# A streaming encoder step in fp32 on eight cores: the later weight blocks loaded as 2 MB pairs with 16 KB rows, and GpSimd's first constants loaded later

**Profile.** One profiled execution on the slowest core, in us unless ns is written; L12 is line 12 of the kernel. 1 busy time (PEld: TensorE's weight loads), 2 busy tenths in 40 slices (PEclk: granted clock), 3 DMA queues, 4 the chain that ended last, 5 costly groups with the idle time before them and its releaser, 6 DMA issues. The chain is left out here.

```text
span 910.5 us, 11505 instructions; the slowest of 8 cores (905.9 to 910.5 us)
## 1 busy us (share of the span) xinstructions
PE 877.0 (96%) x4665; PEld 730.0 (80%) x4665; DVE 678.0 (74%) x502; ACT 585.2 (64%) x515; POOL 26.9 (3%) x44
## 2 busy tenths in 40 slices
PE   8999999999999999999999999999999898899977
PEld 7999999999998777788888778888878786677755
DVE  5754554554556658798888798888789998999887
ACT  4644343343344586677777586776577786898775
POOL 1000000000000004000000000000000000000000
PEclk9999999999999999999999999999999999999999
DMA  8999965554554895999999999999999999999992
GB/s 252 336 339 336 301 223 188 186 186 149 187 189 170 217 318 193 315 341 336 340 340 335 337 334 336 333 335 341 340 334 337 339 333 330 337 337 340 335 314 87
DMA packets 39779, 262.99 MB, mean 289 GB/s; under 512 B 4704, under 2 KB 5104, under 8 KB 9104
## 3 DMA queue, kind: packets, MB, share of 16 engines
q1 hardware_dynamic: 38336, 257.53, 84.0%
q0 software_dynamic: 1392, 4.74, 2.2%
HBM read 260.55 MB, written 1.70 MB: 288 GB/s over the span
## 5 line engine op out<-in xcount | busy, mean ns | idle before, releaser
L733 DVE TENSOR_TENSOR wlo_sb<-raw_sb,whi_sb 128x2048 fp32r<-128x2048 f32 x239 | 543.9, 2294 | 175.8 <-ACT whi_sb L429 174.8
L429 ACT ACTIVATE whi_sb<-raw_sb 128x2048 fp32r<-128x2048 f32 x240 | 454.4, 1908 | 182.6 <-PE bank L1161 90.8
L1159 PE MATMUL bank<-whi_sb,xhi_sb 128*128 128x512 f32 x360 | 145.1, 403 | 2.0 <-DVE xlo_sb L782 0.9
L1160 PE MATMUL bank<-wlo_sb,xhi_sb 128*128 128x512 f32 x360 | 142.4, 396 | 0.0
L1161 PE MATMUL bank<-whi_sb,xlo_sb 128*128 128x512 f32 x360 | 142.2, 395 | 0.0
L1265 PE MATMUL bank<-xhi_sb,whi_sb 128*128 128x256 f32 x480 | 135.1, 281 | 2.1 <-DVE wlo_sb L733 2.1
L1266 PE MATMUL bank<-xlo_sb,whi_sb 128*128 128x256 f32 x480 | 134.8, 281 | 0.0
L1267 PE MATMUL bank<-xhi_sb,wlo_sb 128*128 128x256 f32 x480 | 134.7, 281 | 0.0
L1265 PEld LDWEIGHTS bank<-xhi_sb,whi_sb 128*128 128x128 f32 x480 | 90.9, 189 | 2.5 <-DVE wlo_sb L733 2.3
L1267 PEld LDWEIGHTS bank<-xhi_sb,wlo_sb 128*128 128x128 f32 x480 | 91.0, 190 | 0.0
L1266 PEld LDWEIGHTS bank<-xlo_sb,whi_sb 128*128 128x128 f32 x480 | 90.5, 189 | 0.3
(11 more groups left out here) (226 smaller groups left out, 958.7 us busy)
## 6 DMA issues: line engine op xcount, KB each, us to landing
raw_sb<-weights SPq DMA_DIRECT2D x239, 1024.0 KB, 18.7
raw_sb<-weights SPq DMA_DIRECT2D x20, 256.0 KB, 11.2
x_sb<-x SPq DMA_DIRECT2D x2, 512.0 KB, 4.9
z_sb<-norm_post POOLq DMA_DIRECT2D x2, 512.0 KB, 14.0
first_states_sb<-state POOLq DMA_DIRECT2D x1, 512.0 KB, 7.9
last_states_sb<-state POOLq DMA_DIRECT2D x1, 512.0 KB, 8.9
state_out<-first_states_sb POOLq DMA_DIRECT2D x1, 512.0 KB, 11.9
state_out<-last_states_sb POOLq DMA_DIRECT2D x1, 512.0 KB, 13.3
```

The costliest lines, as they stand in the source:

```text
L429: act.activation(whi[:, n % NHI, 0:width(n)], raw[slot_of[n]][:, 0:width(n)], ACT.Copy).then_inc(w_hi, 1)
L733: dve.tensor_tensor(wlo[slot_of[n]][:, 0:width(n)], raw[slot_of[n]][:, 0:width(n)], whi[:, n % NHI, 0:width(n)].bitcast(F32), ALU.subtract ...
L1159: pe.matmul(out, hi, w[0], start=start, stop=False)
L1160: pe.matmul(out, hi, w[1], start=False, stop=False)
```

**Timings so far.**

| | before |
|---|---|
| time, median of 3 runs | 913.54 us (910.77 to 914.46) |
| time of the profiled execution | 912.69 us |
| its span on the slowest core (the others: 905.9 to 909.3) | 910.5 us |
| TensorE (PE) busy | 877.0 us, 96% |
| VectorE (DVE) busy | 678.0 us, 74% |
| ScalarE (ACT) busy | 585.2 us, 64% |
| moved by DMA | 262.99 MB, mean 289 GB/s over the span |
| time from the issue of a 1 MB block to its landing, median | 18.7 us |

**Task.**

```python
D_MODEL = 1024; SEQ = 256; DEC_BATCH = 8; DEC_SEQ = 16; D_FF = 4096; GLA_HEADS = 4; SGU_HALF = 3072

def swiglu_ffn(x, w_gate, w_up, w_down):
    return (jax.nn.silu(x @ w_gate) * (x @ w_up)) @ w_down

def gla_mixer(x, S0, w_in, w_gate2, b_gate, g_norm, w_out):
    B, T, _ = x.shape
    L = min(T, CHUNK)
    N = T // L
    h = x @ w_in
    q, k, v, r, zg = jnp.split(
        h, [GLA_KEY, 2 * GLA_KEY, 2 * GLA_KEY + GLA_VAL, 2 * GLA_KEY + 2 * GLA_VAL], axis=-1)
    g = jax.nn.log_sigmoid((zg @ w_gate2 + b_gate).astype(jnp.float32)) / GLA_TAU
    q = q * (GLA_DK ** -0.5)

    def heads(t, d):
        return jnp.moveaxis(t.reshape(B, N, L, GLA_HEADS, d), 1, 0)

    S, o = lax.scan(gla_chunk, S0.astype(jnp.float32),
                    (heads(q, GLA_DK), heads(k, GLA_DK), heads(v, GLA_DV), heads(g, GLA_DK)))
    o = jnp.moveaxis(o, 0, 1).reshape(B, T, GLA_HEADS, GLA_DV)
    o = rms_norm(o, g_norm).astype(x.dtype).reshape(B, T, GLA_VAL)
    y = (o * jax.nn.silu(r)) @ w_out
    return y, S

def sgu_mixer(x, w_in, b_in, ln_g, ln_b, w_s, b_s, w_out):
    B, T, _ = x.shape
    L = min(T, SGU_CHUNK)
    N = T // L
    z = jax.nn.gelu(x @ w_in + b_in, approximate=False)
    u, v = jnp.split(z, 2, axis=-1)
    v = layer_norm(v, ln_g, ln_b)
    w = jnp.tril(w_s[:, :L, :L])
    vg = v.reshape(B, N, L, SGU_GROUPS, SGU_GROUP_DIM)
    mixed = jnp.einsum('gts,bnsgc->bntgc', w, vg) + b_s[:, :L].T[:, :, None]
    y = (u * mixed.reshape(B, T, SGU_HALF)) @ w_out
    return y, v

def reference(x_prompt, x_sample, state_gla, norm_pre, norm_post, ffn_w_gate, ffn_w_up,
              ffn_w_down, gla_w_in, gla_w_gate2, gla_b_gate, gla_norm, gla_w_out,
              sgu_w_in, sgu_b_in, sgu_ln_g, sgu_ln_b, sgu_w_s, sgu_b_s, sgu_w_out):

    def block(x, s0, i):
        j = i // N_MIXERS
        h = swiglu_ffn(rms_norm(x, norm_pre[i, 0]), ffn_w_gate[i, 0], ffn_w_up[i, 0], ffn_w_down[i, 0])
        x = x + 0.5 * rms_norm(h, norm_post[i, 0])
        hn = rms_norm(x, norm_pre[i, 1])
        if i % N_MIXERS == 0:
            h, st = gla_mixer(hn, s0, gla_w_in[j], gla_w_gate2[j], gla_b_gate[j], gla_norm[j], gla_w_out[j])
        else:
            h, st = sgu_mixer(hn, sgu_w_in[j], sgu_b_in[j], sgu_ln_g[j], sgu_ln_b[j],
                              sgu_w_s[j], sgu_b_s[j], sgu_w_out[j])
        x = x + rms_norm(h, norm_post[i, 1])
        h = swiglu_ffn(rms_norm(x, norm_pre[i, 2]), ffn_w_gate[i, 1], ffn_w_up[i, 1], ffn_w_down[i, 1])
        x = x + 0.5 * rms_norm(h, norm_post[i, 2])
        return x, st

    # the prompt (1 x 256 frames) and the samples (8 x 16 frames) each go through block(…, 0) and block(…, 1)
```

**Change tried.** The blocks 81 to 240 are loaded as 80 pairs, from a second tensor in which the two blocks of a pair lie side by side: one transfer of 2 MB with rows of 16 KB, into one of the neighbouring pairs of slots (0, 1), (2, 3) to (12, 13), or (16, 15) while both are borrowed. A pair is issued when both of its slots are free, and both of its blocks count as landed when the whole transfer has. Slots 14 and 17 take no pair. Blocks 0 to 80 and 241 to 244 are loaded as before.

GpSimd's first constants (consts, segments, g_head, u_bias), which went out as soon as the first norm was computed, now wait until 18 blocks have been used, and the table of rows with them; the table is split into its halves at step 24 of the first FFN, not at step 12.

```diff
--- before.py
+++ after.py
@@ -53,6 +53,7 @@
 LATE = CUM
 
 ROW_SLOTS = 32
+WEIGHT_PAIRS = 80
 SPATIAL_PARTS = ((0, 112), (112, 120), (120, 124), (124, 126), (126, 128))
 
 
@@ -142,6 +143,9 @@
     STAGE_SLOT, V_ROWS_SLOT, X_SLOT = RING, RING + 1, RING + 2
     borrowed = {STAGE_SLOT: (0, chunk0[4] + 2 * VB), X_SLOT: (chunk0[1] + RING + 4, chunk0[5]),
                 V_ROWS_SLOT: (chunk_at(1, ("out", 0, 0)) + RING + 2, chunk0[4] + 8)}
+    PAIR0 = COUNT - 4 - 2 * a["weight_pairs"].shape[0]
+    PAIRS = tuple(range(PAIR0, COUNT - 4, 2))
+    PAIR_SLOTS = [(2 * i, 2 * i + 1) for i in range(RING // 2)] + [(V_ROWS_SLOT, STAGE_SLOT)]
     slot_of, before_in_slot = [], []
     last_in_slot = {slot: None for slot in range(RING)}
     for n in range(COUNT):
@@ -150,14 +154,28 @@
                 last_in_slot[slot] = None
             if n == end:
                 del last_in_slot[slot]
+        if n in PAIRS:
+            free = [pair for pair in PAIR_SLOTS if all(s in last_in_slot for s in pair)]
+            pair = min(free, key=lambda p: max(last_in_slot[s] for s in p))
+            before = max(last_in_slot[s] for s in pair)
+            slot_of += pair
+            before_in_slot += [before, None]
+            last_in_slot.update({pair[0]: n, pair[1]: n + 1})
+            continue
+        if n - 1 in PAIRS:
+            continue
         slot = min(last_in_slot, key=lambda s: (-1 if last_in_slot[s] is None else last_in_slot[s], s))
         slot_of.append(slot)
         before_in_slot.append(last_in_slot[slot])
         last_in_slot[slot] = n
 
+    def landed_slot(n):
+
+        return slot_of[n - 1 if n - 1 in PAIRS else n]
+
     def landings(n):
 
-        return 16 * sum(1 for m in range(n + 1) if slot_of[m] == slot_of[n] and m not in PIECED)
+        return 16 * sum(1 for m in range(n + 1) if landed_slot(m) == landed_slot(n) and m not in PIECED and m - 1 not in PAIRS)
 
     def tokens(t):
         return slice(t * P, (t + 1) * P)
@@ -229,6 +247,7 @@
         h_hi_buf, h_lo_buf = shared(("h_hi", [P, 2, 4, 2 * P], F32R), ("h_lo", [P, 2, 4, 2 * P], F32R))
         active_h_hi, active_h_lo, raw_f, raw_e = shared(("active_h_hi", [P, 2, 4, P], F32R), ("active_h_lo", [P, 2, 4, P], F32R),
                                                         (f"raw{RING + 1}", [P, CHUNK], F32), (f"raw{RING}", [P, CHUNK], F32))
+        _, pair_fe = shared(("under_pair", [P, 2 * D], F32), ("pair_fe", [P, 2 * CHUNK], F32))
         _, wlo_f, wlo_e = shared(("under_wlo", [P, 2 * D], F32), (f"wlo{RING + 1}", [P, CHUNK], F32R), (f"wlo{RING}", [P, CHUNK], F32R))
         q_rows, k_own_rows, k_dec, v_rows = shared(
             ("q_rows", [P, BANK], F32), ("k_own_rows", [P, BANK], F32), ("k_dec", [P, 2, BANK], F32), ("v_rows", [P, 2, D], F32))
@@ -249,7 +268,17 @@
         z = sb("z", [P, 2, D])
         g_pre = sb("g_pre", [P, LAST, DK])
         raw = shared(*((f"raw{i}", [P, CHUNK], F32) for i in range(RING))) + [raw_e, raw_f, raw_g]
+        pair_raw = shared(*((f"pair{i}", [P, 2 * CHUNK], F32) for i in range(RING // 2))) + [pair_fe]
         wlo = [sb(f"wlo{i}", [P, CHUNK], F32R) for i in range(RING)] + [wlo_e, wlo_f, wlo_g]
+
+        def raw_of(n):
+
+            first = next((m for m in (n, n - 1) if m in PAIRS), None)
+            if first is None:
+                return raw[slot_of[n]]
+            pair = pair_raw[PAIR_SLOTS.index((slot_of[first], slot_of[first + 1]))]
+            return pair[:, (n - first) * CHUNK:(n - first + 1) * CHUNK]
+
         whi = sb("whi", [P, NHI, CHUNK], F32R)
         k_rows = z[:, 1, :].rearrange("p (t c) -> p t c", t=2)
         k_masked = k_rows
@@ -369,7 +398,7 @@
         FIRST_SPREAD = 2
         GAIN_BANKS, GAIN_BANKS_GLA = (banks[2], banks[3]), (banks[6], banks[7])
         SPATIAL_ROW = 3 * VB + 2 * (LAST - FIRST_SPREAD + 1)
-        SPLIT_ROWS_AT = len(order_of["ffn"]) // 4
+        CONSTS_AT, SPLIT_ROWS_AT = len(order_of["ffn"]) * 3 // 8, len(order_of["ffn"]) // 2
         K_BANKS, GATE2_BANKS, Z_BANK = (banks[4], banks[5]), (banks[4], banks[5]), banks[7]
         V_BANKS = ((banks[0], banks[1]), (banks[6], banks[3]))
         Q_BANK, R_BANKS, CUM_BANKS, E_LAST_BANK = banks[0], (banks[2], banks[3]), (banks[1], banks[4], banks[5]), banks[7]
@@ -399,9 +430,13 @@
                 if n in PIECED:
                     for q in range(PIECES):
                         at = slice(q * PIECE, (q + 1) * PIECE)
-                        sp.dma_start(raw[slot_of[n]][:, at], a["weights"][n, :, at]).then_inc(piece_landed[n][q], 16)
+                        sp.dma_start(raw_of(n)[:, at], a["weights"][n, :, at]).then_inc(piece_landed[n][q], 16)
                     continue
-                sp.dma_start(raw[slot_of[n]][:, 0:width(n)], a["weights"][n, :, 0:width(n)]).then_inc(landed[slot_of[n]], 16)
+                if n in PAIRS:
+                    at = PAIR_SLOTS.index((slot_of[n], slot_of[n + 1]))
+                    sp.dma_start(pair_raw[at][:, :], a["weight_pairs"][(n - PAIR0) // 2]).then_inc(landed[slot_of[n]], 16)
+                    continue
+                sp.dma_start(raw_of(n)[:, 0:width(n)], a["weights"][n, :, 0:width(n)]).then_inc(landed[slot_of[n]], 16)
             for h in range(2):
                 sp.wait_ge(x_new, 2 * post_at(LAST, 1) - 1 + h)
                 sp.dma_start(outs["y"][:, half(h)], x[OWN:P, 0, half(h)]).then_inc(stored, 16)
@@ -414,7 +449,7 @@
                 act.wait_ge(piece_landed[n][q], 32 if n == PIECED[-1] else 16)
                 if n >= NHI:
                     act.wait_ge(w_used, n - NHI + 1)
-                act.activation(whi[:, n % NHI, at], raw[slot_of[n]][:, at], ACT.Copy).then_inc(w_hi, 1)
+                act.activation(whi[:, n % NHI, at], raw_of(n)[:, at], ACT.Copy).then_inc(w_hi, 1)
 
             def split(n):
                 if n >= COUNT:
@@ -423,10 +458,10 @@
                     for q in range(PIECES):
                         split_piece(n, q)
                     return
-                act.wait_ge(landed[slot_of[n]], landings(n))
+                act.wait_ge(landed[landed_slot(n)], landings(n))
                 if n >= NHI:
                     act.wait_ge(w_used, n - NHI + 1)
-                act.activation(whi[:, n % NHI, 0:width(n)], raw[slot_of[n]][:, 0:width(n)], ACT.Copy).then_inc(w_hi, 1)
+                act.activation(whi[:, n % NHI, 0:width(n)], raw_of(n)[:, 0:width(n)], ACT.Copy).then_inc(w_hi, 1)
 
             def square_y(b, t):
                 for h in range(2):
@@ -716,7 +751,7 @@
             def split_piece(n, q):
                 at = slice(q * PIECE, (q + 1) * PIECE)
                 dve.wait_ge(w_hi, split_at(n, q))
-                dve.tensor_tensor(wlo[slot_of[n]][:, at], raw[slot_of[n]][:, at], whi[:, n % NHI, at].bitcast(F32),
+                dve.tensor_tensor(wlo[slot_of[n]][:, at], raw_of(n)[:, at], whi[:, n % NHI, at].bitcast(F32),
                                   ALU.subtract).then_inc(w_lo, 1)
 
             def split(n):
@@ -728,9 +763,9 @@
                     return
                 dve.wait_ge(w_hi, split_at(n))
                 if n == Z_CHUNK:
-                    dve.tensor_copy(z_weights, raw[slot_of[n]][:, 0:width(n)]).then_inc(w_lo, 1)
+                    dve.tensor_copy(z_weights, raw_of(n)[:, 0:width(n)]).then_inc(w_lo, 1)
                     return
-                dve.tensor_tensor(wlo[slot_of[n]][:, 0:width(n)], raw[slot_of[n]][:, 0:width(n)],
+                dve.tensor_tensor(wlo[slot_of[n]][:, 0:width(n)], raw_of(n)[:, 0:width(n)],
                                   whi[:, n % NHI, 0:width(n)].bitcast(F32), ALU.subtract).then_inc(w_lo, 1)
 
             def scale_y(b, t):
@@ -1100,11 +1135,11 @@
             pool.memset(minus_half[:, :], -0.5).then_inc(half_set, 1)
             pool.wait_ge(half_set, 1)
             boundary(0)
+            pool.wait_ge(w_used, CONSTS_AT)
             pool.dma_start(consts[:, 1:, :], a["consts"][:, 1:RESIDENT, :]).then_inc(small_in, 16)
             pool.dma_start(segments[:, :], a["segments"]).then_inc(small_in, 16)
             pool.dma_start(g_head[:, :], a["gain_head"]).then_inc(small_in, 16)
             pool.dma_start(u_bias[:, :], a["u_bias"]).then_inc(small_in, 16)
-            pool.wait_ge(x_lo, 2 * pre_at(0, 1))
             pool.dma_start(row_table_raw[:, :], a["row_table"]).then_inc(small_in, 16)
             pool.wait_ge(rows_lo, 1)
             load_first_gains()
@@ -1646,6 +1681,12 @@
     return np.stack(chunks)
 
 
+def weight_pairs(chunks):
+
+    chunks = chunks[-4 - 2 * WEIGHT_PAIRS:-4].reshape(WEIGHT_PAIRS, 2, P, CHUNK)
+    return np.ascontiguousarray(chunks.transpose(0, 2, 1, 3)).reshape(WEIGHT_PAIRS, P, 2 * CHUNK)
+
+
 def masks(sample, length):
 
     s, t = np.arange(P)[:, None], np.arange(P)[None, :]
@@ -1719,7 +1760,8 @@
     rows = [w["sgu_ln_g"], w["sgu_ln_b"], w["sgu_b_in"][:, half_sgu:], w["norm_post"].reshape(-1, d)[1:]]
     rows = np.concatenate([r.reshape(-1, BANK) for r in rows])
```

(3 more changed lines are left out.)

**Outcome.** Change in run time: +1.0%.

The changed kernel takes 922.39 us (median of 4 runs, 921.47 to 923.51) against 913.52 us for the kernel before: a ratio of 1.0103, 95% interval 1.0078 to 1.0127. It is slower by 1%. The profiled execution took 923.51 us; the spans of its cores go from 906.7 to 921.4 us, those of the kernel before from 905.9 to 910.5 us. Two executions of the runs further down, one of the kernel before (953.28 us) and one of the kernel with 8 KB rows and separate landings (946.70 us), had a lower granted clock on the cores of one die: they count in the medians given there, but not in the ratios.

A forecast was written before the change was run, and what follows sets the result against it. The prediction took the weight stream as the limit from 370 us on. Its terms, -3 for the start, +9 for the later stream and -7 for larger rows, summed to -1 us: 912.5 us, range 903 to 921 us.

The forecast's parts named there:

- -3 for the start: At the start, constants moved to where the ring is full end the second full block's 3.80 us lateness: 3 us less.
- +9 for the later stream: From the stall at the attention layer's end, pairs make the weight stream later: 6.2 us plus about 3 us.
- -7 for larger rows: In the 160 paired blocks' stream, 16 KB rows halve the packet cost: 4.5 to 9.5 us less, middle 7.
- two blocks for the two unused slots: At the stall ending the attention layer, the ring holds 16 blocks instead of 18: 6.2 us later.
- 3 us for waiting until both slots of a pair are free: In the first pair transfers, a pair goes out only when its second slot is free: about 3 us more.
- a matter of the attention layer alone: The full ring was counted only at the attention layer's end, where the stream was half busy from 345 to 365 us.
- a cost of 7 to 15 ns a packet: From blocks in quarters, 2 KB rows at 306 GB/s against 8 KB at 337; halving it saves 0.9 to 1.9%.
- The wait that was to go: At the start, the second full block reaches ScalarE 3.80 us late and TensorE idles 2.06 us for its low half.
- these constants travel in the same queues as the weights: At the start, GpSimd's 0.27 MB of constants, issued at 9.15 us, were said to share the weights' queues.
- The forecast's strongest way to be wrong: In the weight stream, large rows bring nothing because memory is the limit: 919 us; chance of slower 0.28.

**Why the prediction was wrong.**

It forecast 912.5 us, no real change, in a range up to 921 us; 922.4 us were measured. The sum was a balance of terms of both signs, -3 for the start, +9 for the later stream, -7 for larger rows. The sign of each was right, and so was the total of +9 us. What failed: the sum had no term for two blocks that land together, which cost 4.2 us, and it took 7 us off for larger rows, which gave 3.8 us, and 3 us for the start, which gave 1.4 us. That is 9 us in all.

**The main cause of the slower kernel: the rule by which pairs are issued makes the weight stream later.** The prediction gave it +9 us, two blocks for the two unused slots and 3 us for waiting until both slots of a pair are free. With the pairs' slots and moments of issue but single 1 MB transfers of 8 KB rows, each landing by itself, the kernel was 9.0 us slower than with the later constants alone on the same chip (ratios 1.0084 and 0.9985 to the kernel before), and in 345 to 400 us its cores moved 226 GB/s, as in the changed kernel (227), where the kernel before moved 273. A second chip gave 1.0075 for the same kernel. The total held by luck, as its two parts were off in opposite directions: two slots withheld from single transfers cost 3.3 us and not 6.2, and the wait for both slots the other 5.7 us and not 3. All of it shows up at the end: the boundary before the last FFN came at 771.5 us (772.2 before), and the last FFN took 139.2 us and not 131.3, since only there have the landed blocks run out. What holds the ring at the boundaries was taken for a matter of the attention layer alone. With pairs only from block 113 on, the stretch from 345 to 400 us was back at 280 GB/s, but the next boundaries fell to 308 and 317 GB/s, and it was still 5.1 us slower than with the later constants alone.

**The missing term: two blocks that land together.** The prediction counted nothing for it, though the diff says that both blocks wait for the whole transfer. With 8 KB rows at the same moments, joint landing took 916.59 us and separate landing 912.37 us on one chip: 4.2 us. In the last FFN ScalarE takes each block as it lands. When two land at once it stands idle for up to 2.5 us in the changed kernel (2.0 us before) and then has two to split. On the slowest core it reached the last blocks, which come in quarters, at 893.0 us with joint landings, and found them landed; with separate landings it reached them at 888.5 us and had to wait for one. The Trainium skill, "DMA: Bandwidth & Descriptors", section "Why a DMA increments its semaphore by 16 and not by 1", states that only the full count of 16 means that all the data of a transfer has landed. A 2 MB transfer has one such count for both blocks; no run here waited for less than a full count, and the run that gave two 8 KB transfers a common count shows what waiting for both costs.

**Larger rows, 7 us forecast, 3.8 us measured.** The estimate read a cost of 7 to 15 ns a packet from the blocks in quarters, at the end of the kernel, where the engines were only 94% busy. Redone from the same figures, one engine took 107 ns for 2 KB at 306 GB/s and 389 ns for 8 KB at 337 GB/s: that is 13 ns a packet as it stands, but 4.6 ns once the idle 6% is taken off, and then 16 KB rows save 0.6% of 498 us, 3 us. So the middle of the range was too high by its own figures, and these were of one core: the eight cores moved 273 to 321 GB/s in that stretch. Side by side on one chip, the kernel with 16 KB rows took 912.80 us and the one with 8 KB rows 916.59 us with all else equal, and in 540 to 640 us the cores moved 343 GB/s with 16 KB rows and 341 with 8 KB rows, about 4 ns a packet. Rows of 4 KB against 16 KB, 331 and 342 GB/s on another chip, give about 8 ns. On the chip of the result the mean of 540 to 840 us rose from 336.0 to 337.9 GB/s, but the slowest core stayed at 336: there the end, which is that of the slowest core, got least of it.

**The start, 3 us forecast, 1.4 us measured.** The wait that was to go did go: the second full block comes 0.84 us late and not 3.80 us, and TensorE's 2.06 us of idle time before it are gone. But the time of that wait and the slower clock after it were read from the slowest core alone. In the kernel before TensorE waited there for 2.0 to 2.3 us on cores 1, 2 and 6 and for less than 0.5 us on the other five, and the granted clock fell (to 0.50) on core 2 only. The later constants by themselves gave 1.4 us (ratio 0.9985, 0.9974 to 0.9997). The forecast also said that these constants travel in the same queues as the weights. The profile lists two: q1 with the weights' 257.53 MB and q0, GpSimd's, with 4.74 MB, so that reading was wrong; the wait went all the same.

The measured terms add up to -1.4 + 9.0 + 4.2 - 3.8 = +8 us. The changed kernel was measured against the kernel before on three chips, with ratios of 1.0103, 1.0074 and 1.0055: 9.4, 6.7 and 5.0 us. These are times of the slowest core, and it is mostly this core that differs. As a mean over the spans of the eight cores the changed kernel is longer by 6.7, 6.6 and 6.1 us on the three chips (on the first, 915.0 us in four executions against 908.3 us in the profiled one before). But the slowest core lies 5.3 us above that mean on the first chip and 2.7 and 1.0 us on the others, where the kernel before has 2.2, 2.7 and 2.2 us. In the same means the terms are -1.2 for the later constants, +8.3 for the rule of issue, +2.0 for the joint landing and -2.8 us for the larger rows, 6.3 us in all. So the order of the causes stands, the joint landing costs a typical core about 2 us, and about 3 us of the measured 9.4 us are a slowest core that falls further behind on the chip of the result. Why it does so was not tried. The larger rows do not explain it: in 540 to 640 us they brought 0.6% there too (336.9 to 338.8 GB/s).

The forecast's strongest way to be wrong said that large rows might bring nothing because memory is the limit, 919 us. Rows of 16 KB did bring something, so that is not the reason. The Trainium skill, "DMA: Bandwidth & Descriptors", section "Specifications", gives a limit of about 358 GB/s for the HBM of one core; the highest mean over the cores in any stretch of 100 us here was 343 GB/s with 16 KB rows, which is below it and doesn't decide whether it limits.

**What to carry to other kernels.**

When transfers are merged, price three things apart: the saving per packet (here 3.8 us for half the packets of 168 MB), the later issue because all destinations must be free (9 us with the slots that fit no pair), and the later use because all parts land at once (4 us at the slowest core, 2 us in the mean of the cores). For a stream that limits the end, room in the ring is worth as much as rate: look at every pause of the consumer, since here a ring that wasn't full at the first was full at the next two. And read a term from all cores, not from the slowest one, and compare kernels by the mean over the cores as well as by the slowest: the mean agreed between chips within 0.6 us where the time differed by 4 us.

**What the runs showed of the hardware.**

- A row of 16 KB to one partition is one packet (39,779 packets fell to 28,258, of which 10,240 for 20,480 rows of 8 KB merged in twos), and each transfer less took 16 packets of under 512 B with it (1,280 for 80 transfers).
- The fixed cost of a packet came out at about 8 ns from 4 KB against 16 KB rows (331 against 342 GB/s, with twice as many transfers as well) and at about 4 ns from 8 KB against 16 KB rows side by side (341 against 343 GB/s), so 8 KB rows leave 1% or less to gain.
- The ratio of the same two kernels differed by up to 0.5% between the three chips, more than the intervals measured on one chip suggest: 1.0055 (1.0039 to 1.0072) and 1.0103 (1.0078 to 1.0127). The mean span of the cores rose by 6.1 to 6.7 us on all three; what differed is how far the slowest core lay above the mean, 1.0 to 5.3 us. Each chip was used in one session, so whether it is the chip is not shown. Terms of half a per cent are compared on one chip.
- In one run the cores shared the memory unevenly: with 16 KB rows cores 2 and 3 moved 340 GB/s in 540 to 840 us and cores 0 and 1 337 and 336 (in 400 to 500 us 338 against 329), and cores 2 and 3 ended at 906.7 and 909.0 us, cores 0 and 1 at 919.2 and 921.4 us. Why was not tried.
